# Two row tiles at a time in the MLP's group loop of a two-layer decoder trunk

### What does this kernel compute?

```python
h = rms_norm(x, g[4])
f = jnp.square(jax.nn.relu(h @ w_up[l])) @ w_down[l]   # 1024 -> 4096 -> 1024
x = x + rms_norm(f, g[5])
```

### What was edited?

In the group loop, tiles 0 and 1 are computed together, then tiles 2 and 3. For each of the four 128-deep slices of a block, the first pass is issued for both tiles, then the second pass for both, then the third, so consecutive matmuls write two different banks of `proj`. The waits for an emptied or added bank are made once for a pair and ask for both tiles. The transposes of the memory tiles in the last group come after the whole block in place of after its tiles 0 and 1. The first up projection of each layer (`first_up`) and all projections ahead of the MLP stay as they were, and so do the other engines' programs.

```diff
+            def pair_of_tiles(b_slot, kb, mode, t, moving, hi, lo):
+
+                for k in range(BK):
+                    c = kb * BK + k
+                    first, last = c == 0, kb == KB - 1 and k == BK - 1
+                    w_h, w_l = w_hi[:, b_slot, k], w_lo[:, b_slot, k]
+                    rows = [slice(i * P, (i + 1) * P) for i in (t, t + 1)]
+                    if mode == "tok":
+                        sides = [(hi[:, c, r], lo[:, c, r], w_h, w_l) for r in rows]
+                    else:
+                        sides = [(w_h[:, r], w_l[:, r], hi[:, c], lo[:, c]) for r in rows]
+                    for i in range(2):
+                        nc.tensor.matmul(proj[:, t + i, 0:moving], sides[i][0], sides[i][2], start=first, stop=False)
+                    for i in range(2):
+                        nc.tensor.matmul(proj[:, t + i, 0:moving], sides[i][0], sides[i][3], start=False, stop=False)
+                    for i in range(2):
+                        mm = nc.tensor.matmul(proj[:, t + i, 0:moving], sides[i][1], sides[i][2], start=False, stop=last)
+                        if k == BK - 1:
+                            mm.then_inc(tile_done, 1)
...
-                        for t in range(4):
+                        for t in (0, 2):
                             if kb == 0:
 
                                 if name == "up0":
-                                    pe.wait_ge(added, nth(added, l, g * UP_TILES + (t + 1 - T)))
+                                    pe.wait_ge(added, nth(added, l, g * UP_TILES + (t + 2 - T)))
                                 elif name in ("up1", "dn0"):
-                                    pe.wait_ge(emptied, nth(emptied, l, g * UP_TILES + (HEAD_TILES + 4 * (i - 1) + t + 1)))
+                                    pe.wait_ge(emptied, nth(emptied, l, g * UP_TILES + (HEAD_TILES + 4 * (i - 1) + t + 2)))
                                 else:
-                                    pe.wait_ge(added, nth(added, l, g * UP_TILES + (t + 1)))
+                                    pe.wait_ge(added, nth(added, l, g * UP_TILES + (t + 2)))
                             if name == "dn0" and t == 0:
 
                                 pe.wait_ge(hidden_lo, nth(hidden_lo, l, g * UP_TILES + 4 * (kb + 1)))
                             if i < 2:
-                                mm = block_tile(b % WSLOTS, kb, "feat", t, S, hT_hi, hT_lo, 512)
+                                pair_of_tiles(b % WSLOTS, kb, "feat", t, S, hT_hi, hT_lo)
                             else:
-                                mm = block_tile(b % WSLOTS, kb, "tok", t, 512, uT_hi, uT_lo, 512)
-                            mm.then_inc(tile_done, 1)
-                            if last and name == "dn0" and kb == 1 and t < MT:
+                                pair_of_tiles(b % WSLOTS, kb, "tok", t, 512, uT_hi, uT_lo)
+                        if last and name == "dn0" and kb == 1:
+                            for t in range(MT):
                                 turn_normed(l, "memk", t)
```

### What did one profiled run look like?

The page is one execution under the profiler, slowest core; times in us unless marked ns, Lnnn a source line. Parts: engine busy times, 40 slices in busy tenths (PEclk is TensorE's granted clock), DMA queues, the critical chain, the costliest instruction groups (busy, mean ns, idle before and its releaser), DMA issues.

```text
span 1603.6 us, 21583 instructions
## 1 busy us (share of the span) xinstructions
PE 1567.5 (98%) x8008; PEld 1325.3 (83%) x8008; DVE 698.4 (44%) x840; ACT 575.3 (36%) x870; POOL 172.9 (11%) x195
## 2 busy tenths in 40 slices
PE   5999999999999999999999999999999999999997
PEld 5978798888888888888888788988888988888886
DVE  5323256624464342434571233656246433434345
ACT  5335333534343231313352443335344322232232
POOL 2001620300110000000030017102001100000001
PEclk9999999999999999999999999999999999999999
DMA  6332122431123322233333122125202323323332
GB/s 240 115 96 79 60 87 73 144 119 53 54 79 105 105 85 99 96 125 107 109 124 112 59 86 90 56 82 181 79 27 79 106 79 105 99 84 105 126 110 79
DMA packets 79966, 156.40 MB, mean 98 GB/s; under 512 B 3584, under 2 KB 19712, under 8 KB 79872
## 3 DMA queue, kind: packets, MB, share of 16 engines
q1 hardware_dynamic: 78000, 149.98, 28.3%
q10 hardware_dynamic: 1440, 3.56, 0.6%
q0 software_dynamic: 432, 1.57, 0.3%
HBM read 153.01 MB, written 2.10 MB: 97 GB/s over the span
## 4 chain that ended last, share of the span: by engine, by line
PE 91%; DVE 3%; issue 2%; ACT 2%; DMA 1%; POOL 0%; DVEq 0%; ACTq 0%; POOLq 0%; SPq 0%
PE proj L546 27%; PE proj L548 27%; PE proj L547 27%; PE work L595 2%; PE work L575 2%; PE work L611 1%; PE work L603 1%; PE work L729 1%; PE work L708 1%; PE work L683 1%; ACT w_hi L905 1%; DVE w_lo L1149 1%; DMA w_raw<-in_x_wkv_dram 1%; ACT x_probs L992 0%; DVE x_top L1331 0%
## 5 line engine op out<-in xcount | busy, mean ns | idle before, releaser
L1149 DVE TENSOR_TENSOR w_lo<-w_raw,w_hi 128x2048 fp32r<-128x2048 f32 (+1 forms) x137 | 301.3, 2199 | 487.6 <-ACT w_hi L905 484.9
L905 ACT ACTIVATE w_hi<-w_raw 128x2048 fp32r<-128x2048 f32 (+1 forms) x137 | 250.0, 1825 | 490.0 <-PE proj L548 483.9
L546 PE MATMUL proj<-hT_hi,w_hi 128*128 128x512 f32 (+1 forms) x800 | 298.9, 374 | 4.5 <-DVE w_lo L1149 4.5
L548 PE MATMUL proj<-hT_hi,w_lo 128*128 128x512 f32 (+1 forms) x800 | 297.9, 372 | 0.0
L547 PE MATMUL proj<-hT_lo,w_hi 128*128 128x512 f32 (+1 forms) x800 | 297.8, 372 | 0.0
L546 PE MATMUL proj<-w_hi,hT_hi 128*128 128x512 f32 (+1 forms) x640 | 240.5, 376 | 1.3 <-DVE hT_lo L1210 1.3
L548 PE MATMUL proj<-w_hi,hT_lo 128*128 128x512 f32 (+1 forms) x640 | 232.6, 363 | 0.0
L547 PE MATMUL proj<-w_lo,hT_hi 128*128 128x512 f32 (+1 forms) x640 | 231.9, 362 | 0.0
L546 PE MATMUL proj<-w_hi,uT_hi 128*128 128x512 f32 x512 | 202.8, 396 | 0.0
L548 PE MATMUL proj<-w_hi,uT_lo 128*128 128x512 f32 x512 | 202.6, 396 | 0.0
L547 PE MATMUL proj<-w_lo,uT_hi 128*128 128x512 f32 x512 | 202.5, 396 | 0.0
(11 more groups left out here) (156 smaller groups left out, 1677.5 us busy)
## 6 DMA issues: line engine op xcount, KB each, us to landing
w_raw<-in_w_up_dram SPq DMA_DIRECT2D x32, 1024.0 KB, 5.4
w_raw<-in_w_down_dram SPq DMA_DIRECT2D x32, 1024.0 KB, 5.0
w_raw<-in_w_in_dram SPq DMA_DIRECT2D x28, 768.0 KB, 4.4
w_raw<-in_x_wkv_dram SPq DMA_DIRECT2D x17, 1024.0 KB, 5.1
w_raw<-in_w_out_dram SPq DMA_DIRECT2D x8, 1024.0 KB, 5.3
w_raw<-in_x_wq_dram SPq DMA_DIRECT2D x8, 1024.0 KB, 5.0
w_raw<-in_x_wo_dram SPq DMA_DIRECT2D x8, 1024.0 KB, 5.0
gains<-in_norm_g_dram SPq DMA_DIRECT2D x13, 512.0 KB, 6.0
```

The costliest lines, as they stand in the source:

```text
L546: nc.tensor.matmul(dst, l_hi, r_hi, start=first, stop=False)
L548: return nc.tensor.matmul(dst, l_lo, r_hi, start=False, stop=last)
L905: nc.scalar.activation(w_hi[:, slot, :, 0:cols], w_raw[:, slot, :, 0:cols], ACT.Copy).then_inc(w_hi_done, 1)
L1149: nc.vector.tensor_tensor(w_lo[:, slot, :, 0:cols], w_raw[:, slot, :, 0:cols], w_hi[:, slot, :, 0:cols].bitcast(F32), ALU.subtract).then_i ...
```

### How long did it take before?

| what | us |
|---|---|
| median of the runs | 1605.96 |
| the three runs | 1606.32, 1605.96, 1603.81 |
| the profiled execution: its span, beside the run of 1603.81 that it fits | 1603.6 |
| TensorE matmul busy | 1567.5 (98%) |
| VectorE busy | 698.4 (44%) |
| ScalarE busy | 575.3 (36%) |
| GpSimd busy | 172.9 (11%) |
| last addition of a `dn1` tile, start | 1595.61 |
| last update of `xs`: start, duration | 1599.34, 1.28 |

### What did the forecast say?

The prediction took TensorE's gapless matmuls in the MLP to set the time. It added 7 us of stalls, 4 us of slower clock and 5 us at layer ends to 1606 us: 1622 us, range 1611 to 1628 us.

### Faster or slower?

Slower: a run takes 0.95% more time than it did.

The changed kernel takes 1620.68 us (median of four runs, 1619.21 to 1623.06), the kernel before 1605.51 us in the same comparison. The ratio is 1.0095, with a 95% interval from 1.0083 to 1.0108: 15.2 us more by the medians. The profiled executions have spans of 1621.3 and 1603.6 us.

What follows compares the result with a forecast made beforehand.

Steps and rivals of the forecast that it cites:

- Alternating banks neither shortens nor lengthens a matmul: MLP matmuls on TensorE: bank changes already cost 0.23 us, like steps within a tile, so no gain was expected.
- The rival: Down projections: alternating removes 0.02 us from each of 1,536 matmuls, giving about 1591 us; chance of faster 0.12.
- The late transposes stall TensorE by 3.5 us a layer: Last group of each layer: memory transposes behind the whole block make TensorE wait 3.5 us, twice 7 us.
- A fall of the clock behind each stall, 2 us each: Behind each new stall: matmuls run at 0.21 instead of 0.12 us for a while, 4 us in all.
- The layer boundary, 2.6 us: Between layers: two last tiles finishing together lengthen TensorE's existing wait for VectorE's split by 2.6 us.
- The end, 2.6 us: Behind the kernel's last matmul: about three rounds of VectorE work instead of two lengthen the end by 2.6 us.

### Why was the prediction right?

The forecast was 1622 us, 16 us over the kernel before; measured were 1620.68 us, 15.2 us over it. The main cause is that moving the memory's transposes behind the whole block puts a chain of copies, subtractions and additions between the last matmul of one projection and the first of the next: with the transposes put back into the middle of the block, all pairs kept, the kernel took 1611.22 us, 9.5 us less. The rest is VectorE's work behind the two last tiles of a layer: with the last block of each layer computed tile by tile as well, the kernel took 1605.91 us, as before the change.

- *Alternating banks neither shortens nor lengthens a matmul.* This held. The forecast read it from the step across a tile boundary of the old kernel, where the bank changes anyway: 0.23 us, like the steps within a tile. With pairs kept and both side effects (late transposes, last block in pairs) undone the kernel took 1605.91 us, ratio 1.0001 (0.9992 to 1.0010), with 0.233 us a matmul. The rival, 0.02 us saved on each down matmul, would have given about 1575 us there. The Trainium skill (Perfetto Trace Analysis, Matmul Optimizations) advises to use all PSUM banks for parallelism between instructions. No run here used more banks than before. With both side effects undone, alternating faster among the four of `proj` gained nothing, and that trace shows no wait of TensorE for a bank inside the groups.
- *The late transposes stall TensorE by 3.5 us a layer.* This held in mechanism and size. Sixteen transposes and the wait behind them took 5.09 us in the last group, where the transposes alone take 1.6 us. Two facts made it: VectorE's program has the four subtractions of the transposed memory ahead of the four additions that free the banks, and before the change TensorE had two more tiles of matmuls to do meanwhile. With the transposes alone moved, and no pairs, the stall was 2.50 us as TensorE shows it, against 3.18 us with pairs: the pair's wait for a second addition adds about 0.7 us.
- *A fall of the clock behind each stall, 2 us each.* The fall came, in both layers, but this term was sized too high: matmuls ran at 0.43 in place of 0.23 us for some 3.4 us, and each spell cost 1.6 us. The forecast took its size from the spell behind the wait at the old layer boundary, which lasted about 5 us (815.62 to 820.91); the new ones are shorter. The granted clock went to the lower of its levels, 1.2 GHz (0.50 of full speed from 1587.66 to 1591.07 us), after TensorE had stood for 3.18 us, and came back to 2.4 GHz (1.00 behind it). In the last group it fell only 1.0 us after TensorE had resumed, in the first layer at once. The Trainium skill (TensorE: Matmul & The Clock Gate, Part 1) describes a gate with two states, an idle array at half rate and a busy one at the full rate; the trace agrees in the two rates, 0.43 against 0.23 us a step.
- *The layer boundary, 2.6 us.* It held: the wait for the split of the next weights grew from 2.78 to 5.21 us, 2.43 us more. VectorE makes that split only after the last updates of `xs` (the last one starts at 819.18, the split at 822.44 us).
- *The end, 2.6 us.* It held: from the start of the last matmul to the end of the last update passed 5.44 us before (1595.18 to 1600.62) and 7.79 us after (1610.42, a step of 0.23 us into the last pair, to 1618.21), 2.35 us more. With the last block alone put back to tile by tile the boundary's wait was 2.7 us again, and the last addition was again 5.0 us ahead of the end. That run took 1616.97 us, 3.7 us less; putting the same block back where the transposes were back in the middle already gave 5.3 us. The sum of both terms, 4.8 us, thus stands in the traces, and the times confirm it only to within about 1 us.

Measured terms: 2 x 3.5 + 2 x 1.6 + 2.4 + 2.4 = 15.0 us, beside 15.2 us between the medians. The terms are read from two profiled executions whose spans differ by 17.7 us, so that closeness is in part luck: 3.2 us of the 17.7 us are slow spells in code that the change did not touch (last section). The forecast's 16 us were too high mostly by the price of the slow spells, 4 us for 3.2 us.

### What carries over to other kernels?

Where TensorE hardly waits, as here, a new order of its matmuls has little to gain: ask of each instruction that moves along with it what follows from it on the other engines, and what that stands ahead of in their programs. Small side work such as a transpose belongs in the middle of a block, with enough matmuls behind it to cover the whole chain it starts: here 1.6 us of transposes, moved by half a block, cost 9.5 us in two layers. And finishing tiles in pairs lengthens the tail: the last block is better left tile by tile, where another engine must finish every tile (3.7 to 5.3 us here, by two pairs of medians).

### What did the runs show of the hardware?

The same wait does not always bring a fall of the clock. In the unchanged first up projection of the second layer TensorE waits 2.3 us for a split in both kernels. The kernel before, timeline:

```profile
1242.99 0.39 PE L546 MATMUL proj<-hT_hi,w_hi 128*128 128x256 f32 x1 [2.28 <-DVE w_lo L1149]
...
1247.62 0.36 PE L546 MATMUL proj<-hT_hi,w_hi 128*128 128x256 f32 x1
```

The changed kernel, same place:

```profile
1251.71 0.39 PE L546 MATMUL proj<-hT_hi,w_hi 128*128 128x256 f32 x1 [2.29 <-DVE w_lo L1169]
...
1253.12 0.38 PE L548 MATMUL proj<-hT_hi,w_lo 128*128 128x256 f32 x1
...
1255.22 0.41 PE L547 MATMUL proj<-hT_lo,w_hi 128*128 128x256 f32 x1
...
1257.92 0.36 PE L546 MATMUL proj<-hT_hi,w_hi 128*128 128x256 f32 x1
```

In the second, the matmuls slow down 1.4 us after the wait's end (the first of them at 1253.12, most listed at 0.41 us) and stay slow until about 1256.5 us, at a granted clock of 0.50; in the first there are none, and the clock is 1.00. From the wait's end to the first matmul behind the last transposes of that stretch pass 4.63 us in the first and 6.21 us in the second, 1.6 us more for the same work. In the first layer the same place has a wait of 2.24 us in both kernels, and takes 4.62 and 6.22 us. The change need not be the reason: with only the transposes moved and no pairs, one and the same execution has the spell in its first layer (6.22 us) and not in its second (4.62 us), behind waits of 2.27 and 2.24 us. These spells are part of why the profiled executions differ by more (17.7 us) than the medians (15.2 us). They may also be why the 18 runs of the kernel before beside the experiments spread from 1603.44 to 1609.33 us; no run isolates that.
